# A two-layer decoder trunk on eight cores: the RMSNorm ahead of each FFN is emitted between the first FFN matmuls, and half of its scaling goes from ScalarE to VectorE

## The chip, the cores and the metric

The kernel runs on the eight cores of one Trainium2 chip. Each core computes one sequence of the batch, and the cores exchange nothing. The metric is the device time in microseconds of the slowest core. A core has TensorE (PE: matmuls and transposes), VectorE (DVE), ScalarE (ACT), GpSimd (POOL) and SyncE (SP). Each takes its own instructions in the order in which the program wrote them, and waits at an instruction until the semaphores that it names have been reached.

## The reference, cut to what matters

```python
h = x                                       # per core 2048 x 1024, float32
for layer in range(2):
    hn = rmsnorm(h, norm_mix_w[layer])
    ...                                     # layer 0: conv + HGRN2 mixer, layer 1: retention
    h = h + mix
    hn = rmsnorm(h, norm_ffn_w[layer])      # the norm that is moved
    gate, up = split(hn @ ffn_w_in[layer], 2)
    h = h + (silu(gate) * up) @ ffn_w_out[layer]      # hidden size 2816
return rmsnorm(h, norm_final_w)

def rmsnorm(x, w):
    return x * rsqrt(mean(x * x, axis=-1) + EPS) * w
```

## The kernel before

A core keeps its whole `h` in SBUF as 16 tiles of 128 rows by 1024 columns, and a transposed, normalised bf16 copy `hnT` that every projection reads. The sequence is handled in 4 groups `g` of 512 columns of `hnT`, four tiles each.

**The norm.** `norm_gen(t, ...)` is a generator that emits the norm of one tile in steps: a Square with accumulation on ACT (tile `junk`), one small `TS` on DVE, a Sqrt on ACT, a reciprocal on DVE (the three small ones on `nst`), the scaling of the row by that reciprocal into `xn` on ACT (two buffers, `xn0` and `xn1`), eight 128x128 transposes on PE into one of two PSUM banks, and a DVE multiply by the norm weight into `hnT`. `NormPipe` keeps several tiles in flight: each `tick` moves every tile in flight on by one step, oldest first, and `push` adds a tile. In a full tick the engines get, for a tile p, the multiply into `hnT` (p), the transposes of p+1, the scaling of p+2, the reciprocal of p+3, the Sqrt of p+4, the small `TS` of p+5 and the Square of p+7. Five norms run through it: `np0` before the first mixer, `npH` and `npR` before the two FFNs, one inside the last output projection of the first FFN (`out_proj_add`, one tick after each tile of the sum into `h`), and the final one, which has no `xn`.

**The FFN.** `ffn` begins with `phase()`, a barrier in which every engine waits for all that the others have been given so far. It runs through four groups of hidden columns. For each pair of weight tiles (gate and up, 256 columns) it loops over two halves `ci` and the four groups `g`: eight matmuls of 128x512 for the gate into a PSUM bank, eight for the up part into another, a Silu on ACT, and a DVE multiply of the two into `aT`. An output projection follows, whose results DVE adds to `h`.

**The order.** Nothing is reordered by a scheduler: `S.op` appends to the queue of an engine and writes a wait for each tile (`Res`) that was last written or read elsewhere. A `Res` stands for a whole tile, so that two writers of different halves of one `xn` wait for each other. `npH` and `npR` are emitted in full ahead of `ffn`, so all 16 tiles are normalised before the barrier and the first FFN matmul.

The weights come through a ring of eight slots that POOL fills by DMA as slots come free. `pump()` is first called by the first `W.next` in the first mixer, behind its barrier.

Of the kernel before, what the change touches and what calls it, by code (L numbers as in the profile page):

```python
# [9 lines left out]
AF = mybir.ActivationFunctionType  # L10
ALU = mybir.AluOpType
# [266 lines left out]
def build_program(SL, NS=8):  # L278
    T = SL // 128
    GS = min(512, SL)  # L280
    NG = SL // GS
    TPG = GS // 128
# [38 lines left out]
    h = sbt("h", [128, T, D], F32)  # L321
    r_h = [Res() for _ in range(T)]
# [119 lines left out]
    def norm_gen(t, wcol, final=None):  # L442
        rn = r_nst[t]
        ACT(junk[:], h[:, t, :], AF.Square, [r_h[t]], [r_junk, rn], accum_out=nst[:, t:t + 1])
        yield
        TS("dve", nst[:, 16 + t:17 + t], nst[:, t:t + 1], 1.0 / D, EPS, ALU.mult, ALU.add, [rn], [rn])
        yield
        ACT(nst[:, 16 + t:17 + t], nst[:, 16 + t:17 + t], AF.Sqrt, [rn], [rn])
        yield
        RECIP(nst[:, 32 + t:33 + t], nst[:, 16 + t:17 + t], [rn], [rn])  # L450
        if final is not None:
            o_, ro = final["ot"][t % 2], final["r_ot"][t % 2]
            STT(o_, h[:, t, :], nst[:, 32 + t:33 + t], final["fw"], ALU.mult, ALU.mult,
                [r_h[t], rn, final["r_fw"]], [ro])
            yield
            S.dma("sp", final["ov"][:, t, :], o_, reads=[ro])
            return
        yield
        x_, rx = xn[t % 2], r_xn[t % 2]
        ACT(x_[:], h[:, t, :], AF.Copy, [r_h[t], rn], [rx], scale=nst[:, 32 + t:33 + t])  # L460
        yield
        wb = wcol.unsqueeze(2).to_broadcast([128, KD, 128])
        pt, rpt = tbank()
        for k in range(KD):
            TR(pt[:, k * 128:(k + 1) * 128], x_[:, k * 128:(k + 1) * 128], 128, [rx], [rpt], inc=(k == KD - 1))
        yield
        TT("dve", hnT[:, :, t * 128:(t + 1) * 128], pt[:].rearrange("p (k c) -> p k c", k=KD), wb, ALU.mult,
           [rpt, r_nw], [r_hn[t]])

    class NormPipe:  # L470
        def __init__(self, wcol, final=None):
            self.wcol = wcol
            self.final = final
            self.q = []
            self.fresh = []

        def push(self, t):
            g_ = norm_gen(t, self.wcol, self.final)
            next(g_)
            self.fresh.append(g_)  # L480

        def tick(self):
            for g_ in list(self.q):
                try:
                    next(g_)
                except StopIteration:
                    self.q.remove(g_)
            self.q += self.fresh
            self.fresh = []

        def flush(self):
            while self.q or self.fresh:
                self.tick()

    def hn_reads(g):
        return r_hn[g * TPG:(g + 1) * TPG]
# [309 lines left out]
    assert all(n == 5 for n in tg_calls), tg_calls  # L806
    for w_ in whi + whg + weo:
        W.done(w_[0])
    for t in range(T):
        npH.tick()  # L810
        npH.push(t)
    npH.flush()

    def ffn(l, tail_setup, tail_tile):
        phase()
        tail_setup()
        actT = [BA.alloc(6 * SL).rearrange("p (c s) -> p c s", c=6) for _ in range(2)]
        r_act = [[[Res() for _ in range(NG)] for _ in range(6)] for _ in range(2)]
        sgt = [FA.alloc(GS), FA.alloc(GS)]
        r_sgt = [Res(), Res()]  # L820
        it = 0
        for gi, grp in enumerate(ffn_groups()):
            aT, rA = actT[gi % 2], r_act[gi % 2]
            for li, jp in enumerate(grp):
                ig_, wg, rg = W.next(("ffg", l, jp))
                iu_, wu, ru = W.next(("ffu", l, jp))
                for ci in range(2):
                    jj = li * 2 + ci
                    cs = slice(ci * 128, (ci + 1) * 128)
                    for g in range(NG):  # L830
                        gsl = slice(g * GS, (g + 1) * GS)
                        rhs = [hnT[:, k, gsl] for k in range(KD)]
                        pg, rpg = bank()
                        PROJ(pg[:, 0:GS], [wg[:, k, cs] for k in range(KD)], rhs, [rg] + hn_reads(g), [rpg])
                        pu, rpu = bank()
                        PROJ(pu[:, 0:GS], [wu[:, k, cs] for k in range(KD)], rhs, [ru] + hn_reads(g), [rpu])
                        st_, rst = sgt[it % 2], r_sgt[it % 2]
                        it += 1
                        ACT(st_[:, :], pg[:, 0:GS], AF.Silu, [rpg], [rst])
                        TT("dve", aT[:, jj, gsl], pu[:, 0:GS], st_[:, :], ALU.mult, [rpu, rst], [rA[jj][g]])  # L840
                W.done(ig_)
                W.done(iu_)
            wts = [W.next(("ffo", l, jp)) for jp in grp]
            nk = 2 * len(grp)
            out_proj_add(lambda j, t: aT[:, j, t * 128:(t + 1) * 128], nk,
                         lambda j, half: wts[j // 2][1][:, j % 2, half * 512:(half + 1) * 512],
                         lambda t: [rA[j][t // TPG] for j in range(nk)] + [w_[2] for w_ in wts],
                         after_tile=(tail_tile if gi == len(ffn_groups()) - 1 else None))
            for w_ in wts:
                W.done(w_[0])  # L850
# [7 lines left out]
        S.dma("sp", rot_sb["cos"], rot_d[0], reads=rot_stores, writes=[rot_sb["r"]])  # L858
        S.dma("sp", rot_sb["sin"], rot_d[1], reads=rot_stores, writes=[rot_sb["r"]])

    ffn(0, rot_prefetch, NormPipe(nmw[:, 1, :]))

    phase()
    cosT, sinT, r_cs = rot_sb["cos"], rot_sb["sin"], rot_sb["r"]
# [39 lines left out]
    for hh in range(4):  # L904
# [99 lines left out]
                TT("dve", hs, p[:, :], hs, ALU.add, [rp, r_h[t]], [r_h[t]])  # L1004
                yield

        npR = NormPipe(nfw[:, 1, :])
        gens = [ret_tile(t) for t in range(T)]
        stage_of = [0] * T
        for i in range(T + 3):  # L1010
# [5 lines left out]
                    stage_of[t] += 1  # L1016
        for w_ in wv + wg_ + wo_:
            W.done(w_[0])
    for t in range(T):
        npR.tick()  # L1020
        npR.push(t)
    npR.flush()
    AR.top = AR.n

    fin = {}
# [8 lines left out]
        fin["ot"] = [FA.alloc(D), FA.alloc(D)]  # L1034
        fin["r_ot"] = [Res(), Res()]

    ffn(1, final_setup, NormPipe(None, final=fin))
    assert W.consumed == len(W.lst)
    S.finish("sp")
    return nc  # L1040
# [66 lines left out]
```

How the kernel before makes its waits and increments, by code:

```python
    def _wait(self, e, ev):  # L60
        key, val = ev
        if self.seen[e].get(key, 0) >= val:
            return
        if key == e and (e == "pe" or val > self.val[e]):
            return
        sem = self.sem[key]
        self.prog[e].append(lambda eng: eng.wait_ge(sem, val))
        self.seen[e][key] = val
# [19 lines left out]
    def op(self, e, fn, reads=(), writes=(), inc=True):  # L88
        self._deps(e, reads, writes)
        if inc:
            self.val[e] += 1
            sem = self.sem[e]
            self.prog[e].append(lambda eng: fn(eng).then_inc(sem, 1))
            ev = (e, self.val[e])
        else:
            self.prog[e].append(fn)
            ev = (e, self.val[e] + 1)
        self._commit(ev, reads, writes)
# [1 line left out]
    def dma(self, q, out, in_, reads=(), writes=()):  # L100
        k = self.ring[q][self.ring_i[q]]
        self.ring_i[q] = (self.ring_i[q] + 1) % len(self.ring[q])
        if self.val[k]:
            self._wait(q, (k, self.val[k]))
        self._deps(q, reads, writes)
        sem = self.sem[k]
        self.prog[q].append(lambda eng: eng.dma_start(out=out, in_=in_).then_inc(sem, 16))
        self.val[k] += 16
        ev = (k, self.val[k])
        self._commit(ev, reads, writes)
```

## Time and profile before

| what | value |
|---|---|
| time, median of 3 runs | 2258.7 us (2258.24 to 2260.11) |
| the profiled execution: its own time, its span | 2256.14 us, 2254.5 us |
| spans of the eight cores | 2243.0 to 2254.5 us |
| busy: PE, DVE, ACT, POOL | 88%, 51%, 36%, 23% of the span |
| mean granted TensorE clock | 0.937 of full speed |

The profile is of the slowest core. PE is busy for most of the span, so what matters is the stretches in which it has little to do: times below are microseconds from the start of the span, and a stretch is read from the start of the last work of one phase to the first matmul of the next.

### The profile page before, as it was taken

Reading aid. Unit: us, or ns where it says so; the run is one execution under the profiler, and the core shown is the slowest. Engines: PE = TensorE matmul, PEld = TensorE weight load, DVE = VectorE, ACT = ScalarE, POOL = GpSimd, SP = SyncE. Lnnn points to the kernel's source line nnn. Section 1 sums busy time; section 2 is a strip of 40 time slices with the busy share of each in tenths; the row PEclk is TensorE's granted clock in tenths of the full one; section 3 lists DMA queues with packets and bytes.
Section 4 is the critical chain, followed back from the end, with each engine's and each line's share of the span. In section 5 each row is a group of like instructions: output and inputs, shape, how many; then the busy total and the mean of one; then the engine's idle time right before and its main releaser. Section 6 shows DMA issues by size and latency. Waiting matters only on the chain.

```text
span 2254.5 us, 34621 instructions; the slowest of 8 cores (2243.0 to 2254.5 us)
## 1 busy us (share of the span) xinstructions
PE 1979.2 (88%) x11304; PEld 1079.1 (48%) x11304; DVE 1159.6 (51%) x2354; ACT 805.8 (36%) x1415; POOL 511.2 (23%) x504
## 2 busy tenths in 40 slices
PE   2688739999599999999899898898996899999995
PEld 2233317777344444444466365464563444444442
DVE  3477555666423323143867577576675324142427
ACT  6010775666721110102546155164265410101014
POOL 0100122333100000000265654654653000000000
PEclk9988979999589999999899899998997799999998
DMA  4633210000322321232110500502304131232103
GB/s 157 79 57 55 37 19 1 2 2 2 56 57 38 47 38 29 38 47 38 29 20 1 71 11 6 76 1 27 55 1 57 26 40 29 38 46 39 19 10 149
DMA packets 107726, 87.45 MB, mean 39 GB/s; under 512 B 11872, under 2 KB 92000, under 8 KB 107296
## 3 DMA queue, kind: packets, MB, share of 16 engines
q0 software_dynamic: 98688, 60.83, 20.0%
q1 hardware_dynamic: 8864, 24.42, 3.3%
q8 instruction: 95, 1.56, 0.3%
q14 instruction: 79, 0.65, 0.1%
HBM read 135.56 MB, written 10.49 MB: 65 GB/s over the span
## 4 chain that ended last, share of the span: by engine, by line
PE 73%; DVE 10%; issue 7%; ACT 6%; POOL 2%; DMA 2%; DVEq 0%; SPq 0%; ACTq 0%; POOLq 0%
PE pm L371 71%; PE pm L380 2%; ACT arena L386 2%; ACT junk L388 2%; POOL arena L392 2%; DVE arena L392 2%; DVE h L392 1%; DVE arena L396 1%; DVE arena L398 1%; DVE arena L402 1%; ACT L386 1%; DVE arena L652 1%; DMA wring<-even_w_in 1%; ACT xn L386 0%; DVE arena L975 0%
## 5 line engine op out<-in xcount | busy, mean ns | idle before, releaser
L371 PE MATMUL pm<-hnT,wring 128*128 128x512 bf16 x3968 | 889.4, 388 | 58.7 <-DVE arena L392 23.5
L386 ACT ACTIVATE arena<-pm 128x512 f32<-128x512 f32 (+4 forms) x528 | 305.7, 592 | 1056.9 <-PE pm L371 1010.4
L371 PEld LDWEIGHTS pm<-hnT,wring 128*128 128x128 bf16 x3968 | 393.9, 100 | 552.9 <-issue 106.2
L371 PE MATMUL pm<-wring,arena 128*128 128x512 bf16 x2176 | 523.3, 391 | 60.1 <-DVE h L392 54.5
L392 DVE TENSOR_TENSOR arena<-pm,arena 128x256 f32<-128x256 f32 (+3 forms) x544 | 260.3, 512 | 600.0 <-PE pm L371 550.2
L392 POOL TENSOR_TENSOR arena<-arena 128x512 bf16<-128x512 f32 (+3 forms) x320 | 348.8, 1093 | 488.2 <-ACT arena L386 252.2
L392 DVE TENSOR_TENSOR h<-pm,h 128x512 f32<-128x512 f32 x448 | 308.0, 688 | 208.6 <-PE pm L371 204.2
L371 PE MATMUL pm<-wring,hnT 128*128 128x256 bf16 (+1 forms) x3072 | 362.2, 277 | 30.9 <-POOL arena L392 26.8
L371 PEld LDWEIGHTS pm<-wring,arena 128*128 128x128 bf16 x2176 | 204.1, 99 | 328.4 <-issue 118.3
L371 PEld LDWEIGHTS pm<-wring,hnT 128*128 128x128 bf16 (+1 forms) x3072 | 312.8, 104 | 71.8 <-issue 44.8
L386 ACT ACT_TABLE_LOAD x189 | 242.5, 1283 | 233.5 <-POOL arena L392 119.1
L371 PE MATMUL pm<-arena 128*128 128x512 bf16 (+5 forms) x936 | 158.4, 277 | 3.6 <-DVE arena L398 2.5
L107 POOL DMA_DIRECT2D wring<-ffn_w_in x44 | 39.0, 888 | 477.4 <-PE pm L371 477.3
L380 PE MATMUL pm<-ident,xn 128*128 128x128 bf16 x512 | 60.6, 292 | 84.7 <-ACT nst L386 76.0
L402 DVE SCALAR_TENSOR_TENSOR arena<-arena,pm 128x128 f32<-128x128 f32 (+1 forms) x232 | 117.8, 508 | 28.4 <-PE pm L371 18.3
L371 PEld LDWEIGHTS pm<-arena 128*128 128x128 bf16 (+3 forms) x936 | 80.2, 102 | 58.5 <-issue 9.1
L380 PEld LDWEIGHTS pm<-ident,xn 128*128 128x128 bf16 x512 | 46.3, 131 | 103.0 <-issue 103.0
L388 ACT ACTIVATE junk<-h 128x1024 bf16<-128x1024 f32 x80 | 83.8, 1047 | 25.4 <-DVE nst L409 14.0
L396 DVE TENSOR_SCALAR arena<-arena 128x128 bf16<-128x128 f32 (+2 forms) x196 | 75.7, 386 | 25.5 <-ACT arena L386 4.6
L107 POOL DMA_DIRECT2D wring<-ffn_w_out x22 | 15.5, 708 | 314.9 <-PE pm L371 314.9
L386 ACT ACTIVATE arena<-arena 128x1 f32<-128x1 f32 (+2 forms) x136 | 49.7, 377 | 98.4 <-DVE arena L392 48.6
L380 PE MATMUL pm<-ident,arena 128*128 128x128 bf16 (+2 forms) x640 | 62.8, 218 | 16.1 <-POOL arena L392 16.1
(42 smaller groups left out, 772.3 us busy)
## 6 DMA issues: line engine op xcount, KB each, us to landing
wring<-ffn_w_in POOLq DMA_DIRECT2D x44, 512.0 KB, 6.8
wring<-odd_w_in POOLq DMA_DIRECT2D x24, 512.0 KB, 8.2
wring<-ffn_w_out POOLq DMA_DIRECT2D x22, 512.0 KB, 7.5
h<-x SPq DMA_DIRECT2D x16, 512.0 KB, 12.2
out<-arena SPq DMA_DIRECT2D x16, 512.0 KB, 2.7
wring<-even_w_in POOLq DMA_DIRECT2D x10, 512.0 KB, 11.8
wring<-odd_w_out POOLq DMA_DIRECT2D x8, 512.0 KB, 9.7
wring<-even_w_out POOLq DMA_DIRECT2D x4, 512.0 KB, 15.0
```

The costliest lines, as they stand in the source:

```text
L107: self.prog[q].append(lambda eng: eng.dma_start(out=out, in_=in_).then_inc(sem, 16))
L371: S.op("pe", lambda e: e.matmul(out, lhsT=lhsT, rhs=rhs, start=start, stop=stop), reads, writes, inc)
L380: S.op("pe", lambda e: e.transpose(out=out, in_=in_, identity=idn), list(reads) + [r_id], writes, inc)
L386: S.op("act", lambda e: e.activation(out=out, in_=in_, func=func, scale=scale), reads, writes)
L388: S.op("act", lambda e: e.activation(out=out, in_=in_, func=func, scale=scale, accum_out=accum_out), reads, writes)
L392: S.op(eng, lambda e: e.tensor_tensor(out=out, in0=in0, in1=in1, op=op), reads, writes)
L396: S.op(eng, lambda e: e.tensor_scalar(out=out, in0=in0, scalar1=s1, scalar2=None, op0=op0), reads, writes)
L398: S.op(eng, lambda e: e.tensor_scalar(out=out, in0=in0, scalar1=s1, scalar2=s2, op0=op0, op1=op1), reads, writes)
L402: S.op("dve", lambda e: e.scalar_tensor_tensor(out=out, in0=in0, scalar=scalar, in1=in1, op0=op0, op1=op1), reads, writes)
L652: S.op("dve", lambda e: e.tensor_tensor_scan(out=bb[:, :], data0=smask[:, 0:GS], data1=sg[:, :], initial=0.0, op0=ALU.mult, op1=ALU.add), ...
```

## The change

The norms `npH` and `npR` are no longer emitted ahead of `ffn`. They are handed to it as `lead`. In the first pair of weight tiles the loop is turned around, `g` outside and `ci` inside, and before each `g` the new `ensure` ticks the pipe until the four tiles of that group are done. The two other edits are in `norm_gen`, and so act on all norms but the final one: ACT scales only the first 512 columns into `xn`, and DVE scales the other 512 by a `TS`.

```diff
@@ norm_gen
-        ACT(x_[:], h[:, t, :], AF.Copy, [r_h[t], rn], [rx], scale=nst[:, 32 + t:33 + t])
+        ACT(x_[:, 0:512], h[:, t, 0:512], AF.Copy, [r_h[t], rn], [rx], scale=nst[:, 32 + t:33 + t])
+        TS("dve", x_[:, 512:1024], h[:, t, 512:1024], nst[:, 32 + t:33 + t], None, ALU.mult, None, [r_h[t], rn], [rx])
@@ NormPipe
+        def ensure(self, t_need):
+            while not all(self.done.get(t_, False) for t_ in range(t_need + 1)):
+                self.tick()
+                self.ticks += 1
+                if self.pushed < T:
+                    self.push(self.pushed)
+                    self.pushed += 1
@@ before each FFN (npR alike)
-    for t in range(T):
-        npH.tick()
-        npH.push(t)
-    npH.flush()
@@ ffn(l, tail_setup, tail_tile, lead=None)
-                for ci in range(2):
+                first = (lead is not None and gi == 0 and li == 0)
+                order = ([(ci, g) for g in range(NG) for ci in range(2)] if first
+                         else [(ci, g) for ci in range(2) for g in range(NG)])
+                for (ci, g) in order:
                     jj = li * 2 + ci
                     cs = slice(ci * 128, (ci + 1) * 128)
-                    for g in range(NG):
+                    if True:
+                        if first and ci == 0:
+                            lead.ensure(g * TPG + TPG - 1)
                         gsl = slice(g * GS, (g + 1) * GS)
...
-    ffn(0, rot_prefetch, NormPipe(nmw[:, 1, :]))
+    ffn(0, rot_prefetch, NormPipe(nmw[:, 1, :]), lead=npH)
...
-    ffn(1, final_setup, NormPipe(None, final=fin))
+    ffn(1, final_setup, NormPipe(None, final=fin), lead=npR)
```

PE's order at the entry of the first FFN, as a difference (the rows that write `pm` from `ident,xn` are the transposes of the norm, those from `hnT,wring` the FFN matmuls, eight transposes to a tile):

```order
-L380 MATMUL pm<-ident,xn 128x128 x128
-L371 MATMUL pm<-hnT,wring 128x512 x384
+L380 MATMUL pm<-ident,xn 128x128 x40
+L371 MATMUL pm<-hnT,wring 128x512 x32
+L380 MATMUL pm<-ident,xn 128x128 x32
+L371 MATMUL pm<-hnT,wring 128x512 x32
+L380 MATMUL pm<-ident,xn 128x128 x32
+L371 MATMUL pm<-hnT,wring 128x512 x32
+L380 MATMUL pm<-ident,xn 128x128 x24
+L371 MATMUL pm<-hnT,wring 128x512 x288
```

The transposes of 16 tiles stood in one piece before 384 FFN matmuls. Now 5, 4, 4 and 3 tiles stand before the four groups, which have 32 matmuls each.

DVE's order there in the kernel before, the end of the norm and what follows (`arena<-pm,arena` is the multiply of the up part with the Silu, `hnT` the multiply by the norm weight):

```order
L392 TENSOR_TENSOR hnT<-pm,nfw 128x8x128
L409 RECIPROCAL nst<-nst 128x1
L392 TENSOR_TENSOR hnT<-pm,nfw 128x8x128
L409 RECIPROCAL nst<-nst 128x1
L392 TENSOR_TENSOR hnT<-pm,nfw 128x8x128 x3
L392 TENSOR_TENSOR arena<-pm,arena 128x512 x24
```

and in the changed kernel around the first of the four groups (`xn<-h,nst` is the half of the scaling that came to DVE):

```order
L392 TENSOR_TENSOR hnT<-pm,nfw 128x8x128
L396 TENSOR_SCALAR xn<-h,nst 128x512
L409 RECIPROCAL nst<-nst 128x1
L398 TENSOR_SCALAR nst<-nst 128x1
L392 TENSOR_TENSOR arena<-pm,arena 128x512 x2
L392 TENSOR_TENSOR hnT<-pm,nfw 128x8x128
L396 TENSOR_SCALAR xn<-h,nst 128x512
L409 RECIPROCAL nst<-nst 128x1
L398 TENSOR_SCALAR nst<-nst 128x1
L392 TENSOR_TENSOR hnT<-pm,nfw 128x8x128
```

The two multiplies of an FFN group, which need that group's matmuls, stand in DVE's queue ahead of the norm of the next four tiles.

ACT's order around the same group in the changed kernel (`arena<-pm` is the Silu, `nst` the Sqrt, `junk,nst` the Square):

```order
L386 ACTIVATE nst<-nst 128x1
L388 ACTIVATE junk,nst<-h 128x1024
L386 ACTIVATE arena<-pm 128x512 x2
L386 ACTIVATE xn<-h,nst 128x512
L386 ACTIVATE nst<-nst 128x1
L388 ACTIVATE junk,nst<-h 128x1024
L386 ACTIVATE xn<-h,nst 128x512
```

The two Silus stand ahead of the next four ticks' scaling, Sqrt and Square, where before all 16 Sqrts stood ahead of the first Silu.

## Rows read from the trace of the kernel before

**Rows 1.** The page: busy time of PE and the other engines.

```profile
PE 1979.2 (88%) x11304; PEld 1079.1 (48%) x11304; DVE 1159.6 (51%) x2354; ACT 805.8 (36%) x1415; POOL 511.2 (23%) x504
```

**Rows 2.** Timeline, entry of FFN 0: start, length, engine, line, out<-in, count [idle<-releaser].

```profile
584.16 1.05 ACT L388 ACTIVATE junk<-h 128x1024 bf16<-128x1024 f32 x1
...
585.39 1.06 ACT L388 ACTIVATE junk<-h 128x1024 bf16<-128x1024 f32 x1
...
591.26 0.69 DVE L392 TENSOR_TENSOR h<-pm,h 128x512 f32<-128x512 f32 x1 [2.19 <-PE pm L371]
...
592.10 0.20 ACT L386 ACTIVATE nst<-nst 128x1 f32<-128x1 f32 x1 [4.32 <-DVE nst L398]
...
596.88 1.23 DVE L392 TENSOR_TENSOR hnT<-pm,nfw 128x1024 bf16<-128x1024 bf16 x1 [0.85 <-PE pm L380]
...
603.50 1.23 DVE L392 TENSOR_TENSOR hnT<-pm,nfw 128x1024 bf16<-128x1024 bf16 x1 [0.82 <-PE pm L380]
...
624.87 2.42 DVE L392 TENSOR_TENSOR hnT<-pm,nfw 128x1024 bf16<-128x1024 bf16 x2 [0.28 <-PE pm L380]
...
627.54 40.71 PE L371 MATMUL pm<-hnT,wring 128*128 128x512 bf16 x178 [1.59 <-DVE hnT L392]
...
631.19 1.28 ACT L386 ACT_TABLE_LOAD   x1 [6.50 <-PE pm L371]
...
632.49 0.60 ACT L386 ACTIVATE arena<-pm 128x512 f32<-128x512 f32 x1
633.46 0.69 DVE L392 TENSOR_TENSOR arena<-pm,arena 128x512 bf16<-128x512 f32 x1 [6.17 <-PE pm L371]
```

**Rows 3.** Timeline, entry of FFN 1.

```profile
1732.39 0.69 DVE L392 TENSOR_TENSOR h<-pm,h 128x512 f32<-128x512 f32 x1 [2.19 <-PE pm L371]
...
1768.77 31.49 PE L371 MATMUL pm<-hnT,wring 128*128 128x512 bf16 x138 [1.58 <-DVE hnT L392]
```

**Rows 4.** Windows: busy of PE, PEld, DVE, ACT, POOL, then granted clock, DMA share, GB/s.

```profile
602.00:607.00 5.00, 2.31 (x20) 1.86 (x21) 3.35 (x9) 5.00 (x11) 0.00 (x0) 0.50 0.14 26
...
631.00:632.00 1.00, 1.00 (x4) 0.36 (x3) 0.00 (x0) 0.81 (x1) 0.00 (x0) 0.56 0.45 188
...
1711.00:1712.00 1.00, 0.36 (x5) 0.18 (x3) 0.86 (x2) 0.69 (x1) 1.00 (x1) 1.00 0.00 0
...
1714.00:1715.00 1.00, 0.00 (x0) 0.00 (x0) 0.97 (x2) 0.00 (x0) 0.47 (x2) 0.50 0.00 0
...
1771.00:1772.00 1.00, 1.00 (x4) 0.30 (x3) 0.00 (x0) 0.00 (x0) 0.00 (x0) 0.53 0.24 82
```

**Rows 5.** Groups by form, 591 to 628 us: busy, mean ns, idle before.

```profile
L392 DVE TENSOR_TENSOR hnT<-pm,nfw 128x1024 bf16<-128x1024 bf16 x16 | 19.5, 1223 | 10.3 <-PE pm L380 10.3
L386 ACT ACTIVATE xn<-h,nst 128x1024 bf16<-128x1024 f32 x16 | 18.2, 1136 | 0.4 <-DVE nst L409 0.3
```

**Rows 6.** Groups by form, whole span: the nearest to a half scaling.

```profile
L386 ACT ACTIVATE arena<-pm 128x512 bf16<-128x512 f32 x64 | 38.1, 595 | 143.2 <-PE pm L371 142.4 <-ACT arena L386 0.5
...
L396 DVE TENSOR_SCALAR arena<-arena,small 128x512 f32<-128x512 f32 x20 | 9.9, 496 | 2.1
...
L396 DVE TENSOR_SCALAR arena<-arena 128x512 f32<-128x512 f32 x4 | 1.7, 427 | 4.6 <-ACT arena L386 4.6
```

**Rows 7.** Timeline, first mixer: such a scaling while POOL issued DMAs.

```profile
130.11 0.69 DVE L396 TENSOR_SCALAR arena<-arena,small 128x512 f32<-128x512 f32 x1
```

**Rows 8.** Timeline, POOL's first weight DMAs, behind the first norm.

```profile
59.16 5.41 POOL L107 DMA_DIRECT2D wring<-even_w_in  x6 [58.46 <-DVE arena L565]
```

**Rows 9.** Window after the load of x, same columns as rows 4.

```profile
40.00:45.00 5.00, 2.55 (x22) 2.11 (x23) 3.12 (x9) 5.00 (x9) 0.00 (x0) 1.00 0.05 17
```

**Rows 10.** Timeline, DVE in the last output projection of FFN 0.

```profile
1078.77 1.21 DVE L392 TENSOR_TENSOR hnT<-pm,nmw 128x1024 bf16<-128x1024 bf16 x1
...
1080.02 1.48 DVE L392 TENSOR_TENSOR h<-pm,h 128x512 f32<-128x512 f32 x2
...
1081.42 1.22 DVE L392 TENSOR_TENSOR hnT<-pm,nmw 128x1024 bf16<-128x1024 bf16 x1
```

More of the change, by code:

```diff
@@ L475, in __init__ @@
             self.fresh = []
+            self.ticks = 0
+            self.pushed = 0
+            self.done = {}
         def push(self, t):
@@ L479, in push @@
             next(g_)
-            self.fresh.append(g_)
+            self.fresh.append((t, g_))
         def tick(self):
-            for g_ in list(self.q):
+            for (t_, g_) in list(self.q):
                 try:
@@ L486, in tick @@
                 except StopIteration:
-                    self.q.remove(g_)
+                    self.q.remove((t_, g_))
+                    self.done[t_] = True
             self.q += self.fresh
@@ L808, in build_program, with ffn @@
         W.done(w_[0])
-    for t in range(T):
-        npH.tick()
-        npH.push(t)
-    npH.flush()
-    def ffn(l, tail_setup, tail_tile):
+    def ffn(l, tail_setup, tail_tile, lead=None):
         phase()
@@ L1005, in ret_tile @@
                 yield
-        npR = NormPipe(nfw[:, 1, :])
         gens = [ret_tile(t) for t in range(T)]
@@ L1018, in build_program @@
             W.done(w_[0])
[L1019 to L1022, printed above, removed]
+    npR = NormPipe(nfw[:, 1, :])
     AR.top = AR.n
```

## The prediction

> **What bounds the kernel now.** I read the page first: PE is busy for 88% of the span [rows 1], so a change off PE pays only where PE stands idle. I went then to the timeline of the entry of FFN 0 [rows 2]. The last sum into `h` starts at 591.26 and ends at 591.95; the first FFN matmul starts at 627.54. Those 35.6 us are the norm `npH`, with PE doing nothing but transposes. FFN 1 has the same hole, 1733.08 to 1768.77, 35.7 us [rows 3]. A window inside it [rows 4] shows ACT busy for all 5.00 us and DVE for 3.35: the norm is paced by ACT. From 596.88 to 603.50 three tiles pass, 2.2 us each [rows 2]. The same window shows PE at a granted clock of 0.50 of 2.4 GHz although transposes occupy it for 2.31 of 5 us. At the restart of the matmuls the clock is still low: the second 631 to 632 has a mean of 0.56, so it rose at about 631.9, after 4.3 us, and in FFN 1 at about 1771.9, after 3.2 us [rows 4]. What the reader is to see: a hole costs its length, and then some 1.9 us more, half of a mean 3.8 us at half speed.
>
> **The half scaling, by itself.** ACT's scaling takes 1.14 us per tile [rows 5]; its half is an ACT piece of 512 columns, 0.60 [rows 6], so ACT's tick shrinks by 0.54 to about 1.65. The DVE half does not appear in the trace. The nearest row is the 512-column `TENSOR_SCALAR` with a scalar from SBUF, 0.50; the cheapest form takes 0.43 [rows 6], and one beside POOL's DMA issues took 0.69 [rows 7]. I take 0.50, less 0.07 by which neighbours on DVE overlap: 0.43 per tile; 0.36 and 0.62 are the bounds. DVE's own tick is now the multiply into `hnT`, the reciprocal and the small `TS`, together 1.25 (1078.77 to 1080.02, [rows 10]), and 0.43 more: 1.68. So with both halves the norm goes from ACT's 2.2 to DVE's 1.68 per tile. Since both halves write the same `xn` resource, DVE's half also waits for ACT's, and the first tile gains nothing: I count 0.55 of delay before the first `hnT` (a second hop between engines, and the next tile's half ahead of it on DVE).
>
> What does this do to the five norms? The final one has no `xn`. The first, `np0`, gets shorter. In `npH` the `hnT` multiplies run from 596.88 to 627.29, 30.4 us [rows 2], and I take the same for `np0`, whose pipe is the same. Now they take 0.55, thirteen ticks of 1.68 (21.8), one of 1.56 without the small steps, and the last two multiplies 2.42 [rows 2]: 26.4. That is **-4.0 us**, and it counts in full: POOL stands for 58.46 us before the weight DMAs of the first mixer [rows 8], behind the barrier after the norm, and x has landed by 40 us (17 GB/s from then on, [rows 9]), so the weights come 4.0 us earlier too.
>
> In the last output projection of FFN 0 it costs. There DVE has, per tile, the multiply, the small steps and two sums into `h`, and one tick follows the other with no wait: 1078.77 to 1081.42, 2.65 us [rows 10]. ACT is not the bound, and what it gives off falls on DVE: 0.43 for each of 16 tiles. I let the first three be absorbed while the pipe fills, and get 13 x 0.43 = **+5.6 us**.
>
> **The moved norms.** The barrier now stands before the first Square instead of behind the last `hnT`. Before, three Squares ran early, from 584.16 on, 1.23 apart [rows 2]; ACT now starts them at 592.05, and the first Sqrt comes 3.6 us later than 592.10. So the first `hnT` starts at 596.88 + 3.6 + 0.55 = 601.0, the fourth three ticks later at 606.05; it ends at 607.3, and after the 0.25 that lay between `hnT` and matmul (627.29 to 627.54) group 0 starts at 607.5 instead of 627.54: **-20.0 us**.
>
> What matters is what happens next. DVE's queue has both multiplies of group 0 ahead of the norm of tiles 4 to 7. The second needs the last of the group's 32 matmuls. DVE can therefore not touch tile 4's `hnT` while group 0 runs, and PE has nothing to run after group 0 but a few transposes until tile 7 is ready. The two engines take turns; ACT, which only has to be ready with `xn`, is off the path. After a group's last matmul come: 0.3 to the multiply (of 16 matmuls from 627.54 ten take the slow 4.3 us and six 0.216 each, which is 40.71 less 4.3 over the other 168; they end at 633.1, and the multiply starts at 633.46, [rows 2]), 0.63 for it, three ticks of 1.68, the last `hnT` 1.23, and 0.25: 7.45 us of waiting PE. So twice. Before group 3, with no tile left to fetch behind, it is 0.3 + 0.63 + 1.68 + 1.56 + 2.42 + 0.25 = 6.84. Together **+21.7 us**: the hole is cut in four, not covered.
>
> The clock comes on top. After a burst that ended at 1711.4 PE had nothing to do, and by 1714 to 1715 the clock was 0.50 [rows 4]; a gap of 7 us with four tiles of transposes is no busier than the window of 602 to 607, which stayed at 0.50. So groups 1 to 3 each start slow, as group 0 does in both kernels: 3 x 1.9 = **+5.7 us**.
>
> A layer: -20.0 + 21.7 + 5.7 = +7.4. The instructions that only change places cost nothing more: 32 matmuls to a group, 128 transposes and 16 multiplies as before. The loads of cosine and sine in `rot_prefetch`, one SP DMA each, are issued some 35 us earlier, needed only after FFN 0. ACT changes tables four more times per layer (from Silu back to Sqrt and again to Silu, twice), at 1.28 each [rows 2]. Those to Silu lie under the gate's and up's matmuls, as at 631.19. Those back to Sqrt start after the second Silu, at 24 of 32 matmuls. That leaves 1.7 us to the group's end and 2.6 more until the second scaling of the gap is wanted, 4.3 in all, for Silu 0.6, scaling 0.5, load 1.28, Sqrt 0.1 and Square 1.1: 3.6. Cover left: 0.7; without any cover it would be 1.28 twice a layer.
>
> The Trainium skill (ScalarE: Activation LUTs, What ACT_TABLE_LOAD costs) puts a change of tables at 2.66 us, the load and a drain as long again. By that the cover would be short by 0.7 us in two gaps of each layer, and the sum 2.7 us more. In the row the Silu starts 1.30 us after the load does [rows 2], so I go by 1.28.
>
> **Sum.** -4.0 + 5.6 + 2 x 7.4 = +16.4 us. On the profiled execution's own 2256.1 that is 2272.5. That execution lies 2.6 below the median of the runs, 2258.7, so for the median I say 2275.1.
>
> **Rivals.**
> 1. *The clock holds through the gaps.* For it: the bursts are dense and each gap has four tiles of transposes. Against it: the fall within 3 us after 1711.4. Then 2 x 5.7 = 11.4 less: 2263.7, still 0.2% above. The Trainium skill (TensorE: Matmul & The Clock Gate, HAM oscillation) says that a kernel of bursts with waits between them pays the slow start at every burst; by that rule this rival is out.
> 2. *The norm does run under the matmuls.* If DVE came to tiles 4 to 7 while group 0 ran, there would be no gaps and no slow restarts: 2 x -20.0 - 4.0 + 5.6 = -38.4, 2220. The point that decides is whether the second multiply of a group is issued before its matmuls end; the order of DVE's queue says no, and nothing in the trace shows DVE overtaking. Freer ACT alone does not help.
> 3. *The DVE half is dear.* At 0.69 instead of 0.50 (its bf16 output and the port beside DMA are not shown by the row I took): 0.19 for some 13 ticks in `np0` and in FFN 0's tail, 5.0, and for three ticks at the start and some eleven in the gaps of each layer, 5.3. Together 10.3 more: 2285.
> 4. *Small ones cancel.* A cheap half (0.36) takes 3.8 off by the same counts, restarts of 3.2 us at half speed 1.8, and if FFN 0's tail absorbs the DVE half after all, the rest of its 5.6 goes too: 2264 together.
>
> **How the numbers follow.** Alternating with slow restarts 0.68; clock holds 0.08; covered norm 0.06; dear half 0.12; cancelling 0.06. The likeliest gives 2275 with a range of its own of 2269 to 2282. For 8 in 10 I go from rival 1 below, 2263, to a little above rival 3, 2288. 0.2%, 4.5 us, is about what a measurement of this kernel can tell from no change. Rival 2 is all of faster, with 0.01 for a mishap of mine: 0.07. Half of rivals 1 and 4 and a little more fall within 0.2%: 0.09. Slower: 0.84.
>
> **What would show it.** In the changed profile PE should have, at each FFN's entry, four bursts of 32 matmuls, the first some 15.5 us after the last sum into `h`, with idle stretches of about 7 us between them in which DVE is full. The granted clock should read 0.50 at the start of each burst. `hnT` multiplies should follow each other at 1.7 us. In FFN 0's tail the DVE tick should be 3.08 instead of 2.65, and the first weight DMA should be issued at about 55 instead of 59. I am wrong if the multiplies of tiles 4 to 7 start before group 0 ends, if the gaps are below 5 us, or if the `xn` half on DVE takes another time than 0.4 to 0.7.

## The result, and the profile of the changed kernel

The changed kernel takes 2276.2 us, the kernel before, run beside it, 2258.2. The ratio is 1.0076, with a 95% interval of 1.0066 to 1.0087: slower by some 17 to 18 us, where 2275.1 was predicted. In some executions half of the chip's cores run disturbed; these medians and ratios, and all below, leave them out (with them the medians are 2277.3 and 2258.7). The profiled execution took 2274.7 us, its span is 2272.9 (core 6).

The page of the changed kernel, to be held against [rows 1]: PE does the same work in a longer span.

```profile
PE 1954.3 (86%) x11103; PEld 1073.5 (47%) x11304; DVE 1181.9 (52%) x2418; ACT 790.4 (35%) x1423; POOL 511.0 (22%) x504
```

The timeline of the changed kernel at the entry of FFN 0, as in [rows 2] (start, length, engine, line, out<-in, count [idle <- releaser]):

```profile
583.67 0.69 DVE L392 TENSOR_TENSOR h<-pm,h 128x512 f32<-128x512 f32 x1 [2.19 <-PE pm L371]
...
600.88 9.19 PE L371 MATMUL pm<-hnT,wring 128*128 128x512 bf16 x31 [0.62 <-DVE nst L398]
...
609.66 1.28 ACT L386 ACT_TABLE_LOAD   x1
...
610.25 0.69 DVE L392 TENSOR_TENSOR arena<-pm,arena 128x512 bf16<-128x512 f32 x1 [2.76 <-PE pm L371]
610.86 1.21 DVE L392 TENSOR_TENSOR hnT<-pm,nfw 128x1024 bf16<-128x1024 bf16 x1
610.96 0.20 ACT L386 ACTIVATE nst<-nst 128x1 f32<-128x1 f32 x1
...
612.51 1.21 DVE L392 TENSOR_TENSOR hnT<-pm,nfw 128x1024 bf16<-128x1024 bf16 x1
...
612.68 0.72 ACT L386 ACTIVATE xn<-h,nst 128x512 bf16<-128x512 f32 x1 [0.48 <-DVE nst L398]
...
617.13 0.14 PEld L371 LDWEIGHTS pm<-hnT,wring 128*128 128x128 bf16 x2 [0.48 <-issue]
...
617.54 7.71 PE L371 MATMUL pm<-hnT,wring 128*128 128x512 bf16 x31 [0.62 <-DVE xn L396]
...
632.82 8.59 PE L371 MATMUL pm<-hnT,wring 128*128 128x512 bf16 x31 [0.73 <-DVE nst L409]
...
648.28 13.91 PE L371 MATMUL pm<-hnT,wring 128*128 128x512 bf16 x51 [2.14 <-DVE hnT L392]
```

The single hole of 35.6 us has become one of 16.5 (584.36 to 600.88) and three between bursts: the first burst ends at 600.88 + 9.19 = 610.07 and the next starts at 617.54, 7.47 later; then 7.57 (625.25 to 632.82) and 6.87 (641.41 to 648.28). These four lengths are some 0.4 us too long, since on this core the record of a matmul is missing from each burst (x31 where 32 were issued), and it is the first: PEld loads its weights 0.4 us earlier, at 617.13. On the six cores with all 32 the hole is 16.1 and the gaps are 7.09, 7.19 and 6.49 (medians), 20.8 together. What the reader is to see is the order on DVE behind the first burst: the group's last multiply at 610.25, and only then the `hnT` of tile 4 at 610.86, the next at 612.51 (a tick of 1.65), and so on to the next burst. FFN 1 repeats it, here on core 5, which has all records: the first burst 15.8 us behind the last sum into `h`, the first gap 7.09 (1766.44 to 1773.53).

```profile
1741.59 0.69 DVE L392 TENSOR_TENSOR h<-pm,h 128x512 f32<-128x512 f32 x1 [2.18 <-PE pm L371]
...
1758.12 8.32 PE L371 MATMUL pm<-hnT,wring 128*128 128x512 bf16 x32 [0.24 <-DVE hnT L392]
...
1773.53 9.14 PE L371 MATMUL pm<-hnT,wring 128*128 128x512 bf16 x32 [0.24 <-DVE hnT L392]
...
1789.87 9.50 PE L371 MATMUL pm<-hnT,wring 128*128 128x512 bf16 x32 [0.35 <-DVE hnT L392]
...
1805.86 9.42 PE L371 MATMUL pm<-hnT,wring 128*128 128x512 bf16 x37 [1.76 <-DVE hnT L392]
```

Windows of the changed kernel around the first gap (busy of PE, PEld, DVE, ACT, POOL, then the granted clock), as in [rows 4]:

```profile
614.00:615.00 1.00, 0.61 (x8) 0.46 (x8) 1.00 (x4) 1.00 (x3) 0.00 (x0) 1.00 0.00 0
...
616.00:617.00 1.00, 0.92 (x8) 0.65 (x7) 1.00 (x1) 1.00 (x5) 0.00 (x0) 0.50 0.00 0
...
619.00:620.00 1.00, 1.00 (x6) 0.40 (x4) 0.00 (x0) 0.00 (x0) 0.00 (x0) 0.88 0.00 0
```

DVE is full, PE has transposes for a part of the time; the clock falls between 615 and 616 and comes back at about 619.2, with the next burst begun at some 617.1. The next two groups start so too.

The half scaling in the groups by form (busy, mean ns of one, idle before), to be held against [rows 5, 6], and the first weight DMA, as in [rows 8] (there on core 7, here on core 6; the cores' first norms end up to 5.7 us apart, so this one pair of rows isn't the gain):

```profile
L386 ACT ACTIVATE xn<-h,nst 128x512 bf16<-128x512 f32 x64 | 45.7, 713 | 21.9 <-DVE nst L398 12.5 <-DVE nst L409 9.4
...
L396 DVE TENSOR_SCALAR xn<-h,nst 128x512 bf16<-128x512 f32 x64 | 30.7, 479 | 13.7 <-ACT nst L386 13.3 <-DVE hnT L392 0.4
```

```profile
57.24 5.42 POOL L107 DMA_DIRECT2D wring<-even_w_in  x6 [56.54 <-DVE arena L578]
```

FFN 0's last output projection on DVE, as in [rows 10], now goes by ticks of 3.04 us (1095.22 to 1098.26), where they were 2.65:

```profile
1095.22 1.22 DVE L392 TENSOR_TENSOR hnT<-pm,nmw 128x1024 bf16<-128x1024 bf16 x1
...
1098.26 1.22 DVE L392 TENSOR_TENSOR hnT<-pm,nmw 128x1024 bf16<-128x1024 bf16 x1
```

All runs in one table, the experiments too. An entry is the stretch from the end of the last sum into `h` to the end of the eighth multiply into `aT`, that is of the first weight pair; it holds the norm, the gaps and the slow starts. The tail runs from the first sum of FFN 0's last output projection to its last `hnT`. Entries and tail are medians over the cores of the profiled execution (over cores 0 to 3 in the rows marked *), the retention, from its first matmul to its last sum into `h`, is their mean. All lengths are read from the traces.

| kernel | median us | ratio to before (95%) | entry 0 | entry 1 | tail | retention |
|---|---|---|---|---|---|---|
| before | 2258.2 | 1 | 66.3 | 65.9 | 46.1 | 629.8 |
| changed | 2276.2 | 1.0076 (1.0066 to 1.0087) | 74.2 | 72.8 | 51.3 | 633.6 |
| x1, split only | 2253.2 | 0.9973 (0.9955 to 0.9990) | 62.3 | 62.8 | 51.3 | 630.7 |
| x2, interleave only | 2268.7 | 1.0043 (1.0024 to 1.0063) | 71.9 | 71.5 | 46.1 | 629.2 |
| x3, ticks in the groups | 2232.4 | 0.9876 (0.9846 to 0.9907) | 54.0 | 52.4 | 51.3 | 632.9 |
| x4, PE kept busy in the gaps | 2267.8 | 1.0034 (1.0015 to 1.0053) | 68.5 | 67.0 | 51.3 | 637.0 |
| x9, ticks behind the matmuls | 2260.0 | 1.0013 (1.0004 to 1.0022) | 65.3 | 65.6 | 51.4 | 632.1 |
| x6, x3 with the tail unsplit * | 2229.9 | 0.9876 (0.9859 to 0.9894) | 52.9 | 52.7 | 46.5 | 633.0 |
| x5, x6 with an early start | 2224.0 | 0.9852 (0.9831 to 0.9873) | 51.0 | 51.4 | 46.5 | 631.5 |
| x10, x5 with a warm PE | 2221.5 | 0.9843 (0.9828 to 0.9858) | 48.8 | 49.2 | 46.5 | 632.6 |
| x11, three ticks early * | 2228.8 | 0.9866 (0.9847 to 0.9884) | 49.7 | 50.2 | 46.4 | 639.8 |
| x12, x11 with less warming * | 2226.9 | 0.9856 (0.9836 to 0.9875) | 47.8 | 47.9 | 46.4 | 637.5 |
| x7, before with a delay of 1.6 us | 2259.1 (one run) | | 66.1 | 66.0 | 46.1 | 632.2 |
| x8, before with a delay of 4.6 us | 2265.6 (one run) | | 66.2 | 66.1 | 46.1 | 632.6 |

### The profile page after: what moved, and what is told of

It reads as the page before. It is cut to its first block, busy times and chain, and to the rows that moved or that the text cites. A ratio compares the mean times of both kernels' runs of the same rounds, so it can differ in the third digit from the quotient of the medians.

```text
span 2272.9 us, 34448 instructions; the slowest of 8 cores (2258.5 to 2272.9 us)
## 1 busy us (share of the span) xinstructions
PE 1954.3 (86%) x11103; PEld 1073.5 (47%) x11304; DVE 1181.9 (52%) x2418; ACT 790.4 (35%) x1423; POOL 511.0 (22%) x504
## 3 DMA queue, kind: packets, MB, share of 16 engines
q0 software_dynamic: 98688, 60.83, 19.5%
## 4 chain that ended last, share of the span: by engine, by line
PE 72%; DVE 11%; issue 7%; ACT 5%; DMA 2%; POOL 2%; DVEq 0%; SPq 0%; ACTq 0%; POOLq 0%
PE pm L371 70%; ACT arena L386 2%; PE pm L380 2%; DVE arena L396 2%; POOL arena L392 2%; DVE arena L392 2%; DVE arena L402 1%; DVE h L392 1%; DVE arena L398 1%; ACT L386 1%; DVE hnT L392 1%; ACT junk L388 1%; DVE arena L665 1%; DMA wring<-even_w_in 1%; DVE xn L396 1%
## 5 line engine op out<-in xcount | busy, mean ns | idle before, releaser
L371 PE MATMUL pm<-wring,arena 128*128 128x512 bf16 x2059 | 504.4, 392 | 84.0 <-DVE h L392 53.7
L380 PE MATMUL pm<-ident,xn 128*128 128x128 bf16 x512 | 53.6, 268 | 96.2 <-DVE nst L398 86.5
L380 PEld LDWEIGHTS pm<-ident,xn 128*128 128x128 bf16 x512 | 41.4, 120 | 112.9 <-issue 111.3
L386 ACT ACTIVATE arena<-arena 128x1 f32<-128x1 f32 (+2 forms) x136 | 49.7, 377 | 99.6 <-DVE arena L392 49.0
L380 PE MATMUL pm<-ident,arena 128*128 128x128 bf16 (+2 forms) x640 | 62.3, 216 | 13.0 <-POOL arena L392 13.0
## 6 DMA issues: line engine op xcount, KB each, us to landing
wring<-even_w_out POOLq DMA_DIRECT2D x4, 512.0 KB, 14.4
```

What stands on the lines that cost most here:

```text
L371: S.op("pe", lambda e: e.matmul(out, lhsT=lhsT, rhs=rhs, start=start, stop=stop), reads, writes, inc)
L380: S.op("pe", lambda e: e.transpose(out=out, in_=in_, identity=idn), list(reads) + [r_id], writes, inc)
```

## The experiments

My theory was that the gaps come from the order in which the work stands in the queues, that each gap brings a slow start, and that the split of the scaling pays in a norm that stands alone and costs in FFN 0's tail. The rivals: the split makes the loss; ACT is the pace; the clock costs nothing.

### x1 and x2: each half of the change alone

x1 is the kernel before with the two lines of the half scaling; x2 is the changed kernel without them.

```diff
-        ACT(x_[:], h[:, t, :], AF.Copy, ..., scale=nst[:, 32 + t:33 + t])
+        ACT(x_[:, 0:512], h[:, t, 0:512], AF.Copy, ..., scale=nst[:, 32 + t:33 + t])
+        TS("dve", x_[:, 512:1024], h[:, t, 512:1024], nst[:, 32 + t:33 + t], None, ALU.mult, ...)
```

> The kernel before with nothing but the half scaling (ACT scales columns 0 to 511, DVE the rest); the pre-FFN norms stay ahead of the FFNs. By the terms: np0, npH and npR each 3 us shorter (what np0 shows in the changed kernel), FFN 0's tail 5.1 longer: -9 + 5.1 = -4, some 2255 (2250 to 2259). If instead the split is what made the changed kernel slower, this one is slower than 2259 too, up to 2277. The stretch from the last sum into h to the first FFN matmul should be 32 to 33 us instead of 35.6.

> The changed kernel with the scaling whole on ACT again. By the terms of the sum the two FFN entries alone cost: 2 x 7.3 = +14.6, np0 and the tail nothing: some 2273 (2268 to 2278); the idle stretches of PE behind each group of 32 matmuls stay at about 7 us, since DVE's queue paces them. The rival, that the split makes the gaps and ACT alone would be covered by the matmuls, gives a time below 2259. If ACT becomes the pace in the gaps (a tick of 2.2 instead of 1.65) each gap grows by up to 1.6 us and the time to about 2282.

Measured: x1 2253.2, x2 2268.7. The split alone gains 6 us, the interleaving alone loses 10; so the split isn't what made the changed kernel slower. The timeline of x1 at the entry of FFN 0:

```profile
588.55 0.69 DVE L392 TENSOR_TENSOR h<-pm,h 128x512 f32<-128x512 f32 x1 [2.19 <-PE pm L371]
594.86 1.21 DVE L392 TENSOR_TENSOR hnT<-pm,nfw 128x1024 bf16<-128x1024 bf16 x1
596.60 1.21 DVE L392 TENSOR_TENSOR hnT<-pm,nfw 128x1024 bf16<-128x1024 bf16 x1
...
621.61 2.72 PE L371 MATMUL pm<-hnT,wring 128*128 128x512 bf16 x6 [1.73 <-DVE hnT L392]
```

The first matmul comes 32.4 us behind the last sum instead of 35.6. The ticks are 1.74 (594.86 to 596.60), not DVE's 1.68: ACT still sets them while it has a Square in each. In x2 PE's bursts and gaps at the same place:

```profile
605.68 8.19 PE L371 MATMUL pm<-hnT,wring 128*128 128x512 bf16 x32
...
619.88 1.01 PE L380 MATMUL pm<-ident,xn 128*128 128x128 bf16 x8 [1.55 <-ACT nst L386]
620.69 9.21 PE L371 MATMUL pm<-hnT,wring 128*128 128x512 bf16 x32
```

The gap (613.87 to 620.69) is 6.8 us with ACT scaling alone, the two behind it are 5.9 and 5.8, so the rival that freer or busier ACT decides falls. The two parts don't add: -6 and +10 make +4, and together they cost 17 to 18. The entries show why. In the norm that stands alone the split takes 4.0 and 3.1 us off an entry (66.3 to 62.3, 65.9 to 62.8); once the norm is interleaved, DVE is what paces the gaps, and the split adds 2.3 and 1.3 (71.9 to 74.2, 71.5 to 72.8; the three gaps of FFN 0 go from 18.5 to 20.8). What the split earns ahead of the matmuls is thus lost when the norm moves among them: (4.0 + 3.1) + (2.3 + 1.3) = 10.7 us of the 13 to 14 by which the sum of the parts is off. The rest is of the size of what the retention added (below).

### x3 and x9: which queue blocks

x3 keeps the work and changes its order: a tick behind each of a group's four sets of 8 matmuls, and the Silus and multiplies behind the ticks. x9 has the same Silus and multiplies at the end, but the four ticks behind all four sets.

```diff
+ for g in range(NG):
+     for ci in range(2):
+         for (w_, r_) in ((wg, rg), (wu, ru)):
+             PROJ(p[:, 0:GS], [w_[:, k, cs] for k in range(KD)], rhs, ...)
+             if g < NG - 1: lead.step()     # x3: here
+     if g < NG - 1:
+         for _ in range(4): lead.step()     # x9: here instead
+     for ci in range(2):
+         ACT(st_, pg, AF.Silu, ...)
+         TT("dve", aT[:, ci, gsl], pu, st_, ALU.mult, ...)
```

> The changed kernel with another order of the same work: inside the first weight pair each of a group's four sets of 8 matmuls is followed by one tick of the norm for the next group's tiles, and both Silus and both multiplies of the group stand behind its four ticks. If the idle stretches come from the order of DVE's queue (my theory), DVE now has its ticks of 1.65 us beside 8 matmuls of 1.73: the gaps of 7 us and the slow restarts go, some 7 us of transposes enter the stream of matmuls, and each entry is about 20 us shorter than in the changed kernel: 2237 (2230 to 2247), below the kernel before. If the gaps have another cause (say the transposes or ACT with its table loads, 12 us of work for the first group), the time is 2260 to 2277.

> The kernel with the ticks inside the groups, but with the four ticks of a group behind its four sets of matmuls and still ahead of its Silus and multiplies. DVE's queue then has the norm ahead of both multiplies, while PE's queue has the transposes behind the 32 matmuls, as in the changed kernel. If DVE's order alone makes the gaps (as the prediction put it), they go and the time is about 2237. If PE's order blocks as well (the multiply of the second tile needs transposes that stand behind the matmuls), only the first multiply into hnT moves under the matmuls: of each gap of 7.2 us some 1.5 go, 4.5 in each layer: 2268 (2262 to 2273).

Measured: x3 2232.4, 26 us under the kernel before; its entries are 20.2 and 20.4 us shorter than the changed kernel's. PE in x3 has no gap over 0.85 us here: matmuls and transposes alternate.

```profile
599.00 3.57 PE L371 MATMUL pm<-hnT,wring 128*128 128x512 bf16 x8 [0.24 <-DVE hnT L392]
602.36 1.06 PE L380 MATMUL pm<-ident,xn 128*128 128x128 bf16 x8
603.22 2.35 PE L371 MATMUL pm<-hnT,wring 128*128 128x512 bf16 x8
...
627.18 38.17 PE L371 MATMUL pm<-hnT,wring 128*128 128x512 bf16 x176
```

x9 gives 2260.0, neither 2237 nor quite the 2268 for PE's order: some of the gap goes, most stays. DVE and PE in x9 around the first gap:

```profile
601.50 1.22 DVE L392 TENSOR_TENSOR hnT<-pm,nfw 128x1024 bf16<-128x1024 bf16 x1
609.92 1.22 DVE L392 TENSOR_TENSOR hnT<-pm,nfw 128x1024 bf16<-128x1024 bf16 x1 [6.60 <-PE pm L380]
```

```profile
601.22 8.14 PE L371 MATMUL pm<-hnT,wring 128*128 128x512 bf16 x32 [0.24 <-DVE hnT L392]
609.20 1.06 PE L380 MATMUL pm<-ident,xn 128*128 128x128 bf16 x16
...
614.58 8.29 PE L371 MATMUL pm<-hnT,wring 128*128 128x512 bf16 x32 [0.53 <-DVE hnT L392]
```

With DVE's queue cleared, tile 4's `hnT` runs under the matmuls at 601.50, and then DVE waits 6.60 us for the transposes of tile 5, which stand behind the 32 matmuls in PE's queue. The gap is 5.2 us (609.36 to 614.58) instead of 7.1. So two queues block one behind the other: DVE's order is worth some 7 to 9 us of an entry (74.2 to 65.3, 72.8 to 65.6), PE's another 11 to 13 (to 54.0 and 52.4). My expectation for x9 counted 1.5 us per gap and was low: it left out the multiplies, which no longer stand in the gap, and that the slow starts change too. The three gaps together give 5.5 us (20.8 to 15.2), shorter bursts in FFN 1 another 1.6.

### x4: PE kept busy in the gaps

```diff
+ n = (8, 4, 4, 4 if t_need < T - 1 else 0)[i]
+ for m in range(n):
+     MM(pw[:, :], hnT[:, 0, 0:128], hnT[:, 0, 0:512], True, True, ...)
```

> The changed kernel with extra 512-column matmuls behind the transposes in each gap (8, 4, 4 and 4; none behind the last tile's), into a spare bank whose result nobody reads: work that the reference does not need. PE then has no idle stretch over 1 us in the gaps. If the restarts at half clock cost what the rows show (1 to 2 us each, six of them), the time is 6 to 11 us shorter than that of the changed kernel: 2266 to 2271, with the granted clock at 1.00 through the gaps of groups 1 to 3. If the clock at the restarts costs nothing, 2277; if the extra matmuls delay DVE's or PE's next step, more.

Measured: 2267.8, 8 to 10 us less than the changed kernel. The windows of x4 at the end of the first gap and the start of its second group (616.04) show the clock at 1.00:

```profile
615.00:616.00 1.00, 1.00 (x11) 0.51 (x8) 1.00 (x2) 1.00 (x5) 0.00 (x0) 1.00 0.00 0
616.00:617.00 1.00, 1.00 (x6) 0.53 (x6) 0.44 (x3) 0.85 (x2) 0.00 (x0) 1.00 0.00 0
```

The entries are 5.7 and 5.8 us shorter. All of it lies in the bursts. In FFN 1 the second and third take 7.07 us instead of 9.14 and 9.50, and from the start of the fourth to the eighth multiply it is 7.93 instead of 9.21 (medians over the cores with all records): 5.8, or 1.9 for each slow start. The gaps stay, 7.14, 7.14 and 6.39 for 7.09, 7.20 and 6.49.

```profile
1774.27 7.07 PE L371 MATMUL pm<-hnT,wring 128*128 128x512 bf16 x32
...
1788.48 7.07 PE L371 MATMUL pm<-hnT,wring 128*128 128x512 bf16 x32
```

The norm's ticks stay at 1.65 (609.68 to 611.33 for `hnT`). So the clock costs what was reckoned, but doesn't make the gaps. Of the 11.5 us, 3.4 were given back in the retention, which took 637.0 instead of 633.6.

### x5, x6, x10, x11 and x12: what is left at the entry

x6 takes the split out of FFN 0's tail (`split=False` for that one pipe, in x3). x5 adds to that an earlier start. x10 adds extra matmuls ahead of the first group; x11 and x12 put the barrier behind three ticks instead of eleven, with 24 and 10 extra matmuls behind it. The extra matmuls of x4, x10, x11 and x12 aren't part of what is to be computed.

```diff
+ if lead is not None:
+     lead.ensure(TPG - 1)                   # x5, x10
+     for _ in range(3): lead.step()         # x11, x12 instead
  phase()
...
+ n = {0: 24, 6: 4, 7: 4, 8: 4, 9: 4}.get(i, 0)    # x10, per tick; x11 {3: 24, ...}, x12 {3: 10, ...}
```

> The kernel with the ticks inside the groups and nothing changed but FFN 0's tail, where the scaling is whole on ACT again. By the tail's term, 46.1 instead of 51.25 us: 5.1 less, 2227.5 (2224 to 2231). If the retention, which was some 3 us longer in all runs with the split in the tail ahead of it, is longer because of that split, it falls back to 628 to 632 us here and the time to 2224.5; if not, it stays at 633.

> The kernel with the ticks inside the groups, with two more edits: in FFN 0's tail the scaling is whole on ACT again, and the pipe's first ticks, up to tile 3, are issued ahead of the barrier, so that ACT's first three Squares run beside the last sums into h again. By the terms: 5.1 less in the tail and 3.6 less at each FFN's entry, 12 us below the 2233 of the kernel with ticks in the groups: 2220 (2215 to 2225). If the barrier, which now waits for the pipe's work in flight, takes the place of what it gives, 2227.

x6: the tail is 46.5 instead of 51.3, 4.8 less, where 5.1 was expected; the retention stays at 633.0, so the split isn't what lengthens it. In the whole some 2.5 of the 4.8 show (2229.9), and the ratio is that of x3. x5: 2224.0; the first matmul comes 13.5 us behind the last sum instead of 16.2, but the entries gain 3.0 and 1.0 against x3, not 3.6 each. PE in x5 shows what took the place:

```profile
600.62 3.57 PE L371 MATMUL pm<-hnT,wring 128*128 128x512 bf16 x8 [1.57 <-ACT junk L388]
```

The barrier now waits for ACT's Square of a later tile: 1.57 us in which PE has nothing else to wait for.

> The kernel with the early start, with extra 512-column matmuls into a spare bank whose result nobody reads, work that the reference does not need: 24 at the start of each FFN's norm and 4 behind the transposes of tiles 0 to 3. If the slow restart of the first group costs what the rows show (some 2 us), each FFN entry is 2 to 3 us shorter, with a granted clock of 1.00 at the first group's start: some 2221 (2218 to 2224) for 2226. If the extra matmuls delay the transposes, or the clock falls all the same, 2226 or more.

> The kernel with the early start and the extra matmuls, with only three of the pipe's ticks ahead of the barrier (the first three Squares, as in the kernel before) and the others behind it; the 24 extra matmuls stand behind the barrier too. With the whole start ahead of it, PE waited at the barrier 1.87 us for ACT's last Square although the fourth hnT was done. If that wait is the barrier's alone, the first FFN matmul comes some 1.2 to 1.8 us earlier at each FFN (12 us instead of 13.5 after the last sum into h): 2220 to 2221 for 2223. If the Squares behind the barrier delay the first Sqrt instead, as in the changed kernel, 2223 to 2228.

> The kernel with three ticks ahead of the barrier, with 10 extra matmuls behind the barrier instead of 24. With 24 PE was busy with them until 592.0, although tile 0's xn was complete at 588.4, 3.4 us before its transposes started. If that delay is all that took the gain, the first FFN matmul stands 11 us behind the last sum into h at each FFN instead of 14.4 and 14.6, and an entry takes 46.5 us instead of 49.7; with the retention at its 632 to 633 the time is 2217 to 2221. If the barrier's place is worth nothing, the first FFN matmul stands at 13.5 and the time is 2223.

x10: 2221.5, entries 2.2 us shorter than x5's each, within what was expected; its first set of 8 matmuls takes 1.89 us where x5's takes 3.57. x11 missed. Its transposes of tile 0 stand behind the 24 extra matmuls, which end at 590.85 on core 3, while `xn` was complete at 587.26:

```profile
583.58 7.27 PE L371 MATMUL pm<-hnT 128*128 128x512 bf16 x24 [1.07 <-DVE nst L398]
590.68 0.61 PE L380 MATMUL pm<-ident,xn 128*128 128x128 bf16 x8
...
597.71 1.89 PE L371 MATMUL pm<-hnT,wring 128*128 128x512 bf16 x8 [0.65 <-DVE hnT L392]
```

With 10 instead of 24 (x12) the first matmul stands at 12.3 us, against 13.5 in x10 and 14.4 in x11, and the entries are the shortest of all, 47.8 and 47.9; 11 and 46.5 had been expected, since the ten still delay the transposes by some 0.5 us and ACT's tick of 1.74 (593.27 to 595.02 for `hnT`) paces the four tiles (core 1). In the whole this doesn't show: x12's ratio is 0.9856, x10's 0.9843, and x12's retention took 637.5, 4.9 longer. Of the best three, x5, x10 and x12, the measurement can't name the first; all are 1.4 to 1.6% faster than the kernel before.

### x7 and x8: a bare delay ahead of the retention

The retention wasn't touched by the change, yet was 3.8 us longer (629.8 to 633.6). x7 and x8 are the kernel before with 3 and 8 unused DVE scalings ahead of it.

```diff
  ffn(0, rot_prefetch, NormPipe(nmw[:, 1, :]))
+ for _ in range(3):                         # x8: 8
+     TS("dve", junk[:, 0:512], h[:, 0, 0:512], nst[:, 32:33], None, ALU.mult, ...)
```

> The kernel before with 3 DVE scalings of 512 columns (some 1.4 us, results unused) between FFN 0's tail and the retention; work that the reference does not need. If the retention's length hangs on when the clock's changes fall against its waits, a mere delay changes the time from its start to its end (628 to 631 us over the cores of the kernel before) by 2 us or more on most cores; if the half scaling in the tail itself lengthens it, it stays at 628 to 631.

> As the delay of 3, with 8 such scalings (some 3.8 us, near the 5.1 by which the split lengthens the tail). By the theory that the clock's changes fall differently: the retention itself 2 us or more off 628 to 631 on most cores, towards the 633 to 634 of the changed kernel if the longer tail is what shifts it; by the rival 628 to 631.

Counted from its first matmul, the retention takes 632.2 and 632.6 us on the mean, on every core longer than the 631.0 that the slowest core of before needs; its range over the cores is 631.4 to 633.0 and 632.4 to 632.9. A delay that changes no instruction in it thus goes with 2.4 and 2.8 us more, in one profiled execution each. What differs inside is the clock. The mean length less the mean time at half speed is 563.2 us in nine of the eleven kernels without a * in the table: the time at half speed is 66.6 us before, 70.4 in the changed kernel, 69.4 in x8, and makes the whole difference. In x7 and x10 the same rest is 561.9 and 566.6, so there it doesn't. Some 147 to 163 us into the retention PE waits much; windows of 4 us there, first of the changed kernel, then of x2 (core 2, whose retention took 628.1):

```profile
1258.00:1262.00 4.00, 3.06 (x8) 0.86 (x7) 0.69 (x1) 0.00 (x0) 3.90 (x5) 0.50 0.35 30
...
1266.00:1270.00 4.00, 3.28 (x8) 1.34 (x10) 1.04 (x2) 0.00 (x0) 1.09 (x2) 0.50 1.45 198
1270.00:1274.00 4.00, 4.00 (x18) 1.63 (x17) 1.03 (x3) 0.00 (x0) 0.34 (x2) 0.85 1.36 206
```

```profile
1256.30:1260.30 4.00, 2.99 (x12) 1.05 (x9) 1.01 (x2) 0.00 (x0) 4.00 (x5) 0.61 0.32 34
...
1264.30:1268.30 4.00, 4.00 (x13) 1.45 (x12) 0.69 (x1) 0.00 (x0) 1.41 (x2) 0.61 1.38 175
1268.30:1272.30 4.00, 4.00 (x20) 1.84 (x19) 2.45 (x8) 0.00 (x0) 1.30 (x2) 1.00 1.43 201
```

Counted from the retention's first matmul the granted clock is back at 1.00 after 158.4 us in x2 and after 160.1 in the changed kernel, whose work was 1.1 us ahead of x2's before this place and is 1.0 behind it after; two more such places, some 300 and 460 us in, add to it. That a mere shift in time can go with 2 to 3 us more on all eight cores is shown; which shift gives which length is not settled: it reached 637 to 640 in x4, x11 and x12, and in x1, whose tail is as long as the changed kernel's, it is 630.7.

## Why the prediction was right, step by step

- **The entries, +14.8.** Measured +7.9 and +6.9 (74.2 - 66.3 and 72.8 - 65.9), together 14.8. The parts hold too: the first group starts 19.5 and 19.9 us earlier (35.6 to 16.1, 35.7 to 15.8; medians over the cores), where 20.0 was said; the gaps are 7.09 + 7.19 + 6.49 = 20.8, where 21.7 was said, with ticks of 1.65 for 1.68 and shorter hand-overs between PE and DVE; the clock is worth 5.7 and 5.8 (x4), 1.9 for each slow start, as said. These parts make 7.0 and 6.7; what the other 0.9 and 0.2 are is open, so that the 14.8 is met to the tenth is luck.
- **Its reason was half of it.** I wrote that the point that decides is whether the second multiply of a group is issued before its matmuls end. x9 moves that multiply out of the way and keeps 5.2 of 7.1 us of the gap: PE's own queue, with the transposes behind the 32 matmuls, blocks next. Only x3, which mends both, has no gaps, and its entries are 12.3 and 13.5 us under before's, not the 20.0 of rival 2: the transposes of twelve tiles, some 7 us, stand in the stream of matmuls. It comes to 2232.4, not 2220.
- **`np0`, -4.0.** Measured -3.0, the mean over eight cores of the end of the last `hnT` (56.7 to 53.7 us; 53.9 in x1, 56.9 in x2). The term mis-sized is ACT's half: I took 0.60 from a scaling out of PSUM [rows 6], and it takes 0.713. ACT's tick is then 1.74 while Squares last, above DVE's 1.65. The Trainium skill (ScalarE: Activation LUTs, What ACT_TABLE_LOAD costs) says that an operand which points at a [128,1] column adds some 93 ns to an ACTIVATE; by it the half would have been 0.71 (an estimate from its 186 ns, 93 ns and 0.833 ns per element), and the trace agrees.
- **FFN 0's tail, +5.6.** Measured +5.1 (46.1 to 51.3), the tick 3.04 for the 3.08 predicted: the DVE half adds 0.39 to a tick, not 0.43, and 13 times 0.39 is 5.1.
- **The table loads, hidden.** Four more per layer came (197 in the whole, 189 before). In the first gap the load back to Sqrt runs from 609.66 to 610.94, and the scaling that must follow in time starts at 612.68 after 0.48 us of waiting for DVE: cover left, 0.48, where 0.7 was said. The figure of the Trainium skill (ScalarE: Activation LUTs, What ACT_TABLE_LOAD costs), 2.66 us for a change of tables, isn't borne out here: Sqrt starts at 610.96, 1.30 after the load began.
- **Rival 1, the clock holds.** It fell in the gaps, to 0.50 at 616 to 617. The Trainium skill (TensorE: Matmul & The Clock Gate, HAM oscillation) says that a kernel of bursts with waits between them pays at each; the trace agrees: 5.7 us per layer for the three.
- **Rivals 3 and 4.** The DVE half takes 0.479, near the 0.50 taken; neither dear nor cheap. (Rival 4's three terms are 10.3 us together, which gives 2264.8, not 2264.)
- **What I hadn't in the sum.** The first mixer was 3.8 us shorter (mean over the cores from its first matmul to its last sum into `h`, 518.8 to 515.0) and the retention 3.8 longer. They cancel here, so that the total agrees better than terms of +-4 us let one expect: that is luck. Whether the mixer's part is chance isn't settled: it took 517.3 to 518.8 in the four kernels without the split ahead of it (before, x2, x7, x8) and 514.8 to 517.9 in the others.

## What to carry to other kernels

Emitting one pipeline lazily inside another's loop overlaps nothing by itself: each engine works through its queue in the order written, so look on every engine that both use (here DVE, then PE) for what stands ahead of the first instruction that is to overlap. If a whole group of matmuls stands ahead of the next tile's transposes, the hole is only cut into pieces, and each piece adds a slow start of PE; a step of the small pipeline behind every 8 matmuls turned 17 us of loss into 26 us of gain. And two edits must not be priced apart and added when one changes which engine sets the pace: giving ACT's work to DVE gained 3 to 4 us in a norm that stood alone and cost 1 to 2 us in one whose pace DVE set.

## What the runs showed of the hardware that was not expected

- The same code of the retention took between 627.7 and 641.6 us: over the cores of one execution it varied by up to 4.0 (x1), the rest goes with what ran ahead of it. With a bare delay of 1.6 us its mean was 632.2 instead of 629.8. In most kernels the time at half speed makes up the difference. A gain of 3 us at one place of this kernel can be taken back there (x4, x12).
- A scaling on ACT with its factor in SBUF takes 0.713 us for 512 columns from SBUF, against 0.595 for the form without such a factor from PSUM [rows 6], and 0.625 for that form from SBUF; so half the columns were 63% of the whole's 1.136.
- The clock did not fall to half in a gap at once: in the first gap it was 1.00 still at 614 to 615, 4 to 5 us after the last matmul, with a few transposes in between, and was back at full some 2 us after the next burst's start.
